# Ten units of a gate stage over token parts of 512, 512 and 8 in place of 344, 344 and 344

**Trace summary.** How to read it: one execution, slowest core, us unless ns; L and a number is a source line. 1 busy time by engine, 2 the same in 40 slices (tenths; PEclk the granted TensorE clock), 3 DMA queues, 4 the chain that set the end, 5 groups by cost and what they waited for, 6 DMA issues and landing times.

```text
span 2496.2 us, 39804 instructions
## 1 busy us (share of the span) xinstructions
PE 2394.8 (96%) x16096; PEld 2297.9 (92%) x16096; DVE 1620.3 (65%) x2075; ACT 681.4 (27%) x1383; POOL 1021.5 (41%) x569
## 2 busy tenths in 40 slices
PE   7888999999999999999999999999999999999996
PEld 5777889989999999999988999998999999999994
DVE  7677943367766666666764553576766676666676
ACT  5333521154222122222224101125222221211224
POOL 5500034247444443344425533435644443434330
PEclk9898999999999999999999999999999999999998
DMA  7886941111111111111111111111111111111102
GB/s 297 286 325 235 308 154 43 35 34 60 43 51 43 51 39 41 50 51 51 43 35 40 61 50 43 51 34 35 51 51 47 47 43 51 43 51 43 43 26 76
DMA packets 79120, 197.18 MB, mean 79 GB/s; under 512 B 27376, under 2 KB 35056, under 8 KB 78832
## 3 DMA queue, kind: packets, MB, share of 16 engines
q1 hardware_dynamic: 62544, 154.13, 18.1%
q10 hardware_dynamic: 16416, 40.70, 4.7%
HBM read 175.57 MB, written 19.23 MB: 78 GB/s over the span
## 4 chain that ended last, share of the span: by engine, by line
PE 81%; DVE 7%; ACT 3%; DVEq 3%; issue 2%; DMA 2%; POOL 1%; POOLq 1%; SPq 0%; ACTq 0%
PE bank L679 16%; PE bank L681 16%; PE bank L680 16%; PE bank L997 8%; PE bank L999 7%; PE bank L998 7%; PE bank L986 1%; DVEq L2183 1%; PE bank L988 1%; PE bank L987 1%; PE bank L659 1%; PE bank L816 1%; DVE ROWS L2181 1%; PE bank L818 1%; PE bank L817 1%
## 5 line engine op out<-in xcount | busy, mean ns | idle before, releaser
L679 PE MATMUL bank<-HH,WH 128*128 128x344 f32 x2712 | 868.7, 320 | 0.0
L680 PE MATMUL bank<-HL,WH 128*128 128x344 f32 x2712 | 867.2, 320 | 0.0
L681 PE MATMUL bank<-HH,WL 128*128 128x344 f32 x2712 | 867.2, 320 | 0.0
L483 POOL TENSOR_TENSOR WH<-RAW,ZERO 128x1024 fp32r<-128x1024 f32 x178 | 368.0, 2068 | 1187.1 <-PE bank L681 532.5
L485 POOL TENSOR_TENSOR WL<-RAW,WH 128x1024 fp32r<-128x1024 f32 x178 | 505.9, 2842 | 13.9
L681 PEld LDWEIGHTS bank<-HH,WL 128*128 128x128 f32 x2712 | 510.6, 188 | 0.0
L679 PEld LDWEIGHTS bank<-HH,WH 128*128 128x128 f32 x2712 | 510.3, 188 | 0.0
L680 PEld LDWEIGHTS bank<-HL,WH 128*128 128x128 f32 x2712 | 510.2, 188 | 0.0
L2024 DVE SCALAR_TENSOR_TENSOR X<-bank,MOD,X 128x344 f32<-128x344 f32 (+1 forms) x480 | 274.0, 571 | 325.2 <-PE bank L999 240.9
L997 PE MATMUL bank<-GH,WH 128*128 128x344 f32 x1248 | 408.9, 328 | 10.3 <-DVE X L2048 8.0
L999 PE MATMUL bank<-GH,WL 128*128 128x344 f32 x1248 | 400.4, 321 | 0.0
(11 more groups left out here) (343 smaller groups left out, 2700.9 us busy)
## 6 DMA issues: line engine op xcount, KB each, us to landing
RAW<-in_wstream SPq DMA_DIRECT2D x188, 512.0 KB, 3.3
ADA<-in_wada ACTq DMA_DIRECT2D x38, 1024.0 KB, 6.6
s_pack<-PKA SPq DMA_DIRECT2D x7, 832.0 KB, 7.0
PKA<-s_pack SPq DMA_DIRECT2D x10, 512.0 KB, 4.7
XRAW<-in_xT SPq DMA_DIRECT2D x8, 516.0 KB, 15.4
X<-in_xT SPq DMA_DIRECT2D x1, 4128.0 KB, 12.2
ADA<-in_wada SPq DMA_DIRECT2D x4, 1024.0 KB, 8.3
UALL<-in_wada SPq DMA_DIRECT2D x4, 1024.0 KB, 17.5
```

What stands on the lines that cost most here:

```text
L483: pool.tensor_tensor(WH[:, slot, :], RAW[:, slot % 2, :], bc(ZERO[:, :], [128, 1024]), ALU.add).then_inc(s_hi, 1)
L679: pe.matmul(o, wh, hh, start=k == 0, stop=False)
L680: pe.matmul(o, wh, hl, start=False, stop=False)
L681: m = pe.matmul(o, wl, hh, start=False, stop=k == KC - 1)
```

**Timings so far.**

- runs: 2494.37 and 2503.33 us
- profiled execution, first to last instruction: 2496.2 us
- TensorE busy, weight loads busy: 96%, 92% of that span
- VectorE, ScalarE, GpSimd busy: 65%, 27%, 41%
- mean granted TensorE clock: 0.985
- chain that ended last: 81% TensorE, 7% VectorE, 3% ScalarE

**Reference program.**

```python
y = jax.nn.gelu(y).astype(h.dtype)
z = y @ w_glu                       # (tokens, 1024) @ (1024, 2048)
out = z[..., :D_MODEL] * jax.nn.sigmoid(z[..., D_MODEL:])
```

**Modification.** The second of the twelve units (unit 1) keeps its three parts of 344. Units 2 to 11 run over tokens 0 to 511, 512 to 1023 and 1024 to 1031. The number of matmuls (72 a unit), the banks, the semaphores and their counts stay; ScalarE's copies take the same parts.

```diff
+GLU_PARTS = ((0, 512), (512, 512), (SEQ, NS))
...
-            for i in range(1, U_GLU - 4):
-                up_unit(N_GLU + i, i % 4, UP_GLU + i)
+            def split_unit_columns(n, slot, u):
+
+                pe.wait_ge(s_unit, n + 1)
+                for t, (lo, w) in enumerate(GLU_PARTS):
+                    pe.wait_ge(s_ev, 3 * u + t - 5)
+                    for k in range(KC):
+                        wh, wl = WH[:, slot, 128 * k:128 * (k + 1)], WL[:, slot, 128 * k:128 * (k + 1)]
+                        hh, hl = HH[:, k, lo:lo + w], HL[:, k, lo:lo + w]
+                        pe.matmul(BK[3 * (slot % 2) + t][:, 0:w], wh, hh, start=k == 0, stop=False)
+                        pe.matmul(BK[3 * (slot % 2) + t][:, 0:w], wh, hl, start=False, stop=False)
+                        m = pe.matmul(BK[3 * (slot % 2) + t][:, 0:w], wl, hh, start=False, stop=k == KC - 1)
+                    m.then_inc(s_up, 1)
+
+            up_unit(N_GLU + 1, 1, UP_GLU + 1)
+            for i in range(2, U_GLU - 4):
+                split_unit_columns(N_GLU + i, i % 4, UP_GLU + i)
...
                     for t in range(3):
+                        lo, w = (TH * t, TH) if first else GLU_PARTS[t]
                         act.wait_ge(s_up, 3 * UP_GLU + 6 * n + 3 * vg + t + 1)
-                        act.activation((T0, T1)[vg][:, TH * t:TH * (t + 1)], BK[3 * vg + t][:, 0:TH],
+                        act.activation((T0, T1)[vg][:, lo:lo + w], BK[3 * vg + t][:, 0:w],
                                        (ACT.Copy, ACT.Sigmoid)[vg]).then_inc(s_ev, 1)
```

**Outcome.** Run time went up by 1.5%.

Two runs took 2535.60 and 2536.36 us, median 2535.98 us against 2498.85 us: ratio 1.0146, 95% interval 1.0124 to 1.0168, or 37 us more. The forecast was 2522 us.

The account below looks back on a forecast made before the run. TensorE was taken to bound the gate stage: per unit 2.8 us for 24 narrow matmuls less 0.4 us saved, net about 2.3 us, 23 us for ten units, giving 2522 us, range 2508 to 2546 us.

Parts of the forecast that it names:

- TensorE bounds the stage, so its instructions go straight to the end: Gate stage: TensorE and its weight loads busy 20 of 20 us, other engines with room; net 23 us over ten units.
- A narrow matmul costs the load of its weights: Ten units: eight columns can't hide a 128x128 weight load; 24 added matmuls of 0.115 us cost 2.8 us a unit.
- the feared second pass for a narrow fp32r matmul: Narrow matmuls of the ten units take two passes, 0.23 us each: 51 us in all, about 2550 us; slower by over 2%: 0.10.
- a load in half the time: Narrow matmuls of the ten units: 24 would cost 1.4 us a unit, and the sum would be only 10 us.
- Wider parts save the fixed cost of a matmul, 0.4 us a unit: Ten units: with 0.014 us fixed beside the columns, 48 wide matmuls take 10.9 us against 11.4 for 72.
- The stage runs at full clock: Gate stage: granted clock 1.00, that is 2.4 GHz, taken from the kernel before; no term for a fall.
- That a narrow matmul's price would hide behind wide neighbours: Rival in the spread follow-up: a lone narrow matmul's load hides beside wide ones, 0 to 8 us over; no chance given.
- That the parts of 512 themselves take the clock down or wait for their copies: Rival in the three-narrow follow-up: 10 us or more over, or a clock below 1.00 in the stage; no chance given.

**Why the prediction was right in its direction and short by 14 us.**

**The main cause.** The kernel became 37 us slower because 24 matmuls of eight tokens a unit cost 0.111 us each, however narrow they are, and because TensorE's granted clock fell behind most runs of them. The gate stage grew by 41.2 us: about 25 us are the matmuls at full clock, and about 15.5 us are the clock, 0.90 in the mean over the 155 us of the ten units, where it was 1.00 before. With the narrow matmuls spread among the wide ones, nothing left out, the clock stayed at 1.00 and the stage grew by 25.1 us (the kernel took 2520.95 us against 2495.36 before the change). With 3 narrow matmuls a unit in place of 24, which leaves most of the sample tokens' product out, the stage grew by 2.2 us (2498.80 us).

**TensorE bounds the stage, so its instructions go straight to the end: right.** TensorE was busy in all of the 155 us. Of 41.2 us in the stage 37.6 showed in the span, and 2.7 of the difference arose ahead of the stage.

**A narrow matmul costs the load of its weights: right in the price.** It was put at 0.115 us, from plain float32 matmuls of 9 columns earlier in the kernel, and measured 0.111 us. With parts of 512, 392 and 128 tokens the 128 columns were spaced by 0.112 us, the same. So the price does not depend on the columns up to there; the feared second pass for a narrow fp32r matmul, 0.23 us each, is not there at full clock, nor is a load in half the time. The page "TensorE: Matmul & The Clock Gate" of the Trainium skill, section "LDWEIGHTS (loading the stationary operand)", gives a load as its columns over 1.2 GHz, by estimate 0.107 us for 128; the trace agrees within 0.005 us, but only at the clock of 1.00. Where the clock was 0.50, narrow matmuls were 0.21 us apart. So the price follows TensorE's clock; a fixed time to issue an instruction would not have doubled. That it is the load, and nothing else that comes once a matmul, is argued from this and not shown: no run changes the weights alone.

**Wider parts save the fixed cost of a matmul, 0.4 us a unit: half as much.** 0.014 us beside the columns was read from 344 columns, and taken as fixed. But 512 columns took 0.2328 us and not 0.228, so 0.0195 us stood beside them: most of it grows with the width. 72 x 0.1577 less 48 x 0.2328 us are 0.18 us a unit. The difference is 2 us in all.

**The stage runs at full clock: this step failed.** The prediction took the 1.00 of the kernel before over to the kernel after and gave the clock no term. In or behind eight of the ten narrow runs the clock fell to 1.2 GHz for some 3 to 7 us, and a wide matmul took 0.427 us there instead of 0.233. At full clock the time from one narrow run to the next was 13.85 us, with a fall in it 15.4 or 17.0 us. The term that was left out, 15.5 us, is about the size of the miss of 14 us; 23 forecast and 15.5 are 38.5 us, near the 41.2 of the stage. That the measured time still lay in the stated range, up to 2546 us, is due to the range's width and in part luck: the only way to a much slower time that the prediction named was the second pass, and not the clock.

**Rivals.** That a narrow matmul's price would hide behind wide neighbours fell with the narrow ones spread, where each still cost 0.11 us. That the parts of 512 themselves take the clock down or wait for their copies fell with 3 narrow matmuls a unit, clock 1.00. What stays open is why the clock fell at eight runs and not at the other two, alike in their instructions (those from 379.68 and 393.53 us, after which it stayed at 1.00), and why 24 matmuls of 128 columns, as closely spaced, left it at 1.00.

**What to carry to other kernels.**

Splitting a matmul's moving columns unevenly is not neutral: each piece loads its weights again, and a short piece is charged a floor of 0.11 us at full clock here, by estimate what 240 columns take at 0.46 ns each (0.158 us for 344). If an odd few columns must have matmuls of their own, it can pay not to let them stand in a row: spread between wide ones the same 24 a unit cost 15 us less in this kernel. And a forecast that takes the clock from the profile before should ask whether the change leaves the engine the same sort of work.

**What was not expected of the hardware.**

- The granted clock fell from 1.00 to 0.50 while the records show TensorE busy in 2.60 of 2.60 us and its weight loads too: not a gap, but a run of 24 matmuls of eight columns went before it, and this at eight of ten such runs. 24 matmuls of 128 columns in a row, spaced as closely (0.112 us), left it at 1.00.
- At 0.50 a matmul of 512 columns was spaced by 0.427 us, which is 512 columns at 1.2 GHz with nothing beside them; at 1.00 it was 0.2328 us, 0.0195 us over 512 columns at 2.4 GHz. The same page of the Trainium skill, section "Back-to-back issue gap", has formulas for the gap of an isolated matmul that give, by estimate, 0.427 us for the lower clock, which the trace matches, and 0.216 us for the higher, which it does not: these fp32r matmuls take 0.017 us more. Its figure for a stream of loads and matmuls, about 0.131 us for 512 columns, is further off.
- A matmul of eight columns cost 0.111 us at 1.00 and 0.21 us at 0.50: its price nearly doubled with the fall of the clock, though eight columns are a small part of it.
